# First layer's projection and S5 stream: earlier preparation, z first in block 0, halo copies on another engine

**Profiler page.** One profiled execution on the slowest core, in us unless ns is written; L12 is line 12 of the kernel. 1 busy time (PEld: TensorE's weight loads), 2 busy tenths in 40 slices (PEclk: granted clock), 3 DMA queues, 4 the chain that ended last, 5 costly groups with the idle time before them and its releaser, 6 DMA issues.

```text
span 2466.3 us, 36101 instructions; the slowest of 8 cores (2422.6 to 2466.3 us)
## 1 busy us (share of the span) xinstructions
PE 2003.0 (81%) x11428; PEld 944.3 (38%) x11428; DVE 1182.6 (48%) x1831; ACT 858.2 (35%) x1288; POOL 882.7 (36%) x1090
## 2 busy tenths in 40 slices
PE   1377777346998998989969999973698997989897
PEld 0243443212443443434424444432344443444343
DVE  2878777575545545422165333335353453354322
ACT  1247766222623514311033333214343342343211
POOL 1513331054443534422223415434444343345231
PEclk8689988757999999999969999985799998999999
DMA  5357554357998988998744557643789988989896
GB/s 118 58 112 145 123 98 101 91 164 131 143 158 128 146 141 142 135 131 127 123 82 132 160 144 193 172 142 94 142 144 167 200 153 151 185 161 158 138 152 126
DMA packets 236680, 339.82 MB, mean 138 GB/s; under 512 B 74528, under 2 KB 126368, under 8 KB 233936
## 3 DMA queue, kind: packets, MB, share of 16 engines
q0 software_dynamic: 100080, 206.16, 54.4%
q1 hardware_dynamic: 136416, 131.35, 17.7%
HBM read 483.11 MB, written 60.42 MB: 220 GB/s over the span
## 4 chain that ended last, share of the span: by engine, by line
PE 67%; DVE 14%; DMA 6%; issue 5%; ACT 4%; POOL 2%; SPq 1%; DVEq 1%; ACTq 0%; POOLq 0%
PE f_ps L1251 23%; PE f_ps L1264 12%; PE v_pv L2294 9%; PE f_ps L1238 8%; PE q_pq L2040 4%; DMA a_V<-d_V 2%; DVE p_acc L529 2%; PE p_pb L427 2%; DVE f_hn L1348 2%; DMA p_cw<-p_conv 1%; SPq L2424 1%; DMA v_w<-p_vg 1%; PE p_pb L422 1%; PE q_pq L2034 1%; DMA p_wx<-p_wx 1%
## 5 line engine op out<-in xcount | busy, mean ns | idle before, releaser
L1251 PE MATMUL f_ps<-f_hn,f_w 128*128 128x512 bf16 x2816 | 646.7, 387 | 59.9 <-DVE f_hn L1348 59.9
L1251 PEld LDWEIGHTS f_ps<-f_hn,f_w 128*128 128x128 bf16 x2816 | 275.1, 99 | 387.2 <-issue 88.0
L1149 POOL DMA_DIRECT2D f_w<-p_gu x352 | 189.2, 538 | 457.1 <-PE f_ps L1251 388.0
L1264 PE MATMUL f_ps<-f_aT,f_w 128*128 128x512 bf16 x1408 | 313.9, 381 | 0.0
L1332 DVE TENSOR_TENSOR f_aT<-f_sg,f_ps 128x512 bf16<-128x512 f32 x176 | 121.0, 687 | 378.8 <-PE f_ps L1251 351.5
L2294 PE MATMUL v_pv<-v_w,hnT 128*128 128x512 bf16 x1024 | 242.7, 385 | 11.0 <-DVE hnT L2118 10.2
L1303 ACT ACTIVATE f_sg<-f_ps 128x512 f32<-128x512 f32 x176 | 105.2, 598 | 332.7 <-PE f_ps L1251 332.3
L1264 PEld LDWEIGHTS f_ps<-f_aT,f_w 128*128 128x128 bf16 x1408 | 137.1, 98 | 162.6 <-issue 5.3
L1336 DVE TENSOR_TENSOR hT<-f_ps,hT 128x512 f32<-128x512 f32 x64 | 44.3, 692 | 238.2 <-PE f_ps L1264 238.2
L2294 PEld LDWEIGHTS v_pv<-v_w,hnT 128*128 128x128 bf16 x1024 | 98.6, 99 | 140.5 <-issue 32.6
L1149 POOL DMA_DIRECT2D f_w<-p_dn x128 | 68.9, 539 | 184.1 <-PE f_ps L1264 118.4
(11 more groups left out here) (334 smaller groups left out, 3133.6 us busy)
## 6 DMA issues: line engine op xcount, KB each, us to landing
f_w<-p_gu POOLq DMA_DIRECT2D x352, 256.0 KB, 6.2
f_w<-p_dn POOLq DMA_DIRECT2D x128, 352.0 KB, 9.6
f_w<-p_out POOLq DMA_DIRECT2D x64, 256.0 KB, 7.0
p_wide<-p_wide POOLq DMA_DIRECT2D x12, 1024.0 KB, 12.1
p_wx<-p_wx POOLq DMA_DIRECT2D x48, 256.0 KB, 6.5
f_w<-p_out POOLq DMA_DIRECT2D x64, 192.0 KB, 4.9
p_xT<-xT SPq DMA_DIRECT2D x4, 2048.0 KB, 18.5
hT<-xT SPq DMA_DIRECT2D x4, 2048.0 KB, 10.4
```

Of the source, the lines that this page charges most:

```text
L1149: g.dma_start(out=ring[n % R][:, 0:k, :].rearrange("p k f -> p (k f)"), in_=src).then_inc(*w_in[n % R].inc())
L1251: ins = t_.matmul(ps[m % 3][:], w[:, k, :], hn[:, k, :], start=(k == 0), stop=(k == KT - 1))
L1264: ins = t_.matmul(ps[(dt_ + 2) % 3][:], w[:, k, :], aT[:, f, :], start=(f == 0), stop=(f == FT - 1))
```

**Timings so far.**

| | before |
|---|---|
| time, median of 3 | 2467.85 us (2465.36 to 2767.36) |
| profiled execution, its own time | 2467.84 us |
| its span in the profile, slowest core | 2466.3 us |
| spans of the eight cores | 2422.6 to 2466.3 us |
| TensorE busy over the span | 2003.0 us (81%) |
| VectorE busy | 1182.6 us (48%) |
| ScalarE busy | 858.2 us (35%) |
| GpSimd busy | 882.7 us (36%) |
| mean granted clock of TensorE, slowest core | 0.901 |

**Reference program.**

```python
hn = rmsnorm(h, norm_mix_g[0])
proj = hn @ ev_in_w[0]
u, z, xbc, dt_raw = split_cols(proj, (512, 1024, 1536, 16))
y_a = s5_mixer(u, ...)     # 32 groups of 16 channels, 64 complex states each
y_b = ssd_mixer(z, xbc, dt_raw, ...)
# in ssd_mixer: a causal depthwise conv of width 4, then SiLU
y = lax.conv_general_dilated(x, w[:, None, :], window_strides=(1,), padding=[(3, 0)],
                             feature_group_count=ch) + b
xbc = jax.nn.silu(y)
# in s5_mixer: constants of the layer, computed once
step = exp(log_step); a = exp(lam * step)          # complex
k = (a - 1) / lam; bb = k * b                      # complex
xs = associative_scan(a, bb @ u); y = Re(c @ xs) + d_skip * u
```

**Change tried.** The convolution's weights `p_cw` become a tile of the caller and are loaded with the S5 constants. The plan begins with seven S5 steps, then four steps of the projection, then spreads the rest of PREP over 32 projection steps; SyncE's program follows the same plan, so the S5 constants are issued ahead of x. The load of the GLU weights moves to PREP step 8. In block 0 the first four z units come ahead of the first x units, and the normalization of block 1 moves to the units x 4 to 7. ScalarE reads the unshifted tap (k = 3) with its bias straight from PSUM, behind the copy to `xr`; VectorE adds taps 0 to 2. The halo copies go to GpSimd, and `acc` has three buffers.

```diff
@@ p_units
     for b in range(NB):
+        if b == 0:
+            seq += [("z", 0, t) for t in range(4)]
         seq += [("x", b, f) for f in range(4)]
-        seq += [("z", b, t) for t in range(4)]
+        if b > 0:
+            seq += [("z", b, t) for t in range(4)]
         seq += [("x", b, f) for f in range(4, 8)]
@@ project_stream
-    cw = C.sbuf("p_cw", [128, 12, 5], F32)
+    cw, cw_in = T["conv"], C.cw_in
-    acc = C.sbufs("p_acc", 2, [128, 512], F32)
+    acc = C.sbufs("p_acc", 3, [128, 512], F32)
@@ norm_steps
-        if kind == "z" and j < 4:
+        if kind == "z" and j < 4 and b > 0:
             return [(3 + j / 10, b + 1)]
+        if kind == "x" and 4 <= j < 8 and b == 0:
+            return [(3 + (j - 4) / 10, b + 1)]
@@ sp
         nc.sync.dma_start(out=xT[:], in_=xv[:, :, 0:512]).then_inc(*x_in.inc())
-        nc.sync.dma_start(out=cw[:], in_=I["p_conv"]).then_inc(*cw_in.inc())
@@ pool, in each step, behind the weight loads
+            m, kind, b, ft = unit(st, 1)
+            if kind == "x":
+                it = b * 12 + ft
+                if it == 0:
+                    g.wait_ge(*zeroed.at(0))
+                if it >= 3:
+                    g.wait_ge(*tapped.at(3 * (it - 3) + 2))
+                if it >= 12:
+                    g.wait_ge(*halo_out.at(it - 12))
+                g.tensor_copy(xr[it % 3][:, 0:3], halo[:, ft, :]).then_inc(*halo_in.inc())
+                g.wait_ge(*x_copied.at(it))
+                g.wait_ge(*halo_in.at(it))
+                g.tensor_copy(halo[:, ft, :], xr[it % 3][:, 512:515]).then_inc(*halo_out.inc())
@@ act
-        s.wait_ge(*cw_in.at(0))
...
-                    s.copy(xr[it % 3][:, 3:515], bank[:]).then_inc(*p_out.inc())
+                    s.copy(xr[it % 3][:, 3:515], bank[:]).then_inc(*x_copied.inc())
+                    if it == 0:
+                        s.wait_ge(*cw_in.at(0))
+                    if it >= 3:
+                        s.wait_ge(*x_silu.at(it - 3))
+                    s.activation(acc[it % 3][:], bank[:], AF.Identity, bias=cw[:, j, 4:5],
+                                 scale=cw[:, j, 3:4]).then_inc(*p_out.inc())
...
-            m, kind, b, ft = unit(st, 2)
-            if kind == "x":
-                it = b * 12 + ft
-                s.wait_ge(*halo_in.at(it))
-                s.wait_ge(*p_out.at(m))
-                if it >= 2:
-                    s.wait_ge(*x_silu.at(it - 2))
-                s.activation(acc[it % 2][:], xr[it % 3][:, 0:512], AF.Identity, bias=cw[:, ft, 4:5],
-                             scale=cw[:, ft, 0:1]).then_inc(*acc_begun.inc())
@@ dve
-        v.wait_ge(*cw_in.at(0))
-        v.wait_ge(*zeroed.at(0))
             m, kind, b, ft = unit(st, 3)
             if kind == "x":
                 it = b * 12 + ft
-                v.wait_ge(*acc_begun.at(it))
-                for k in range(1, 4):
-                    ...
+                if it == 0:
+                    v.wait_ge(*cw_in.at(0))
+                v.wait_ge(*p_out.at(m))
+                v.wait_ge(*halo_in.at(it))
+                for k in range(3):
+                    v.scalar_tensor_tensor(acc[it % 3][:], xr[it % 3][:, k:k + 512], cw[:, ft, k:k + 1], acc[it % 3][:],
+                                           ALU.mult, ALU.add).then_inc(*tapped.inc())
+                    if k < 2:
+                        v.wait_ge(*tapped.at(3 * it + k))
-            m, kind, b, ft = unit(st, 1)
-            if kind == "x":
-                ...
-                v.tensor_copy(xr[it % 3][:, 0:3], halo[:, ft, :]).then_inc(*halo_in.inc())
-            m, kind, b, ft = unit(st, 2)
-            if kind == "x":
-                ...
-                v.tensor_copy(halo[:, ft, :], xr[it % 3][:, 512:515]).then_inc(*halo_out.inc())
@@ s5_stream, sp
         nc.sync.dma_start(out=gb[:], in_=I["p_glu_b"]).then_inc(*gb_in.inc())
+        nc.sync.dma_start(out=T["conv"][:], in_=I["p_conv"]).then_inc(*C.cw_in.inc())
@@ s5_stream, pool
-        g.dma_start(out=gw[:], in_=I["p_glu_w"]).then_inc(*gw_in.inc())
         for q in range(PREP):
+            if q == 8:
+                g.dma_start(out=gw[:], in_=I["p_glu_w"]).then_inc(*gw_in.inc())
@@ layer0_projections
-    plan, done = [], 0
+    plan, done = [1] * 7 + [0] * 4, 7
     need = {PREP + 24 * b: 4 + C.u_out_index[b] + 3 for b in range(NB)}
-    for p in range(n_p):
+    prep_units = 32
+    for p in range(4, n_p):
         plan.append(0)
-        want = (p + 1) * n_s // n_p
+        q = p - 3
+        if q <= prep_units:
+            want = 7 + (PREP - 7) * q // prep_units
+        else:
+            want = PREP + (n_s - PREP) * (q - prep_units) // (n_p - 4 - prep_units)
         while done < want and need.get(done, 0) <= p + 1:
```

More of the change, by code:

```diff
@@ L267, in p_units, with project_stream @@
     return seq
-def project_stream(C):
+def project_stream(C, T):
     nc, I = C.nc, C.I
@@ L288, in project_stream @@
     pt = C.psum("p_pt", [128, 512], F32)
-    x_in, cw_in, wdt_in = C.event("p_x_in", dma=True), C.event("p_cw_in", dma=True), C.event("p_wdt_in", sw=True)
+    x_in, wdt_in = C.event("p_x_in", dma=True), C.event("p_wdt_in", sw=True)
     wide_in, wx_in = C.slots("p_wide_in", 2, sw=True), C.slots("p_wx_in", 4, sw=True)
@@ L294, in project_stream @@
                                                                      "p_mm", "p_out")
-    zeroed, halo_in, halo_out, acc_begun, tapped, x_silu, x_turned, x_staged = C.events(
-        "p_halo_zeroed", "p_halo_in", "p_halo_out", "p_acc_begun", "p_tapped", "p_x_silu", "p_x_turned", "p_x_staged")
+    zeroed, halo_in, halo_out, x_copied, tapped, x_silu, x_turned, x_staged = C.events(
+        "p_halo_zeroed", "p_halo_in", "p_halo_out", "p_x_copied", "p_tapped", "p_x_silu", "p_x_turned", "p_x_staged")
     units = p_units()
@@ L463, in act @@
                         s.wait_ge(*xc_stored[it % 3].at(store_of(it - 3)))
-                s.activation(xc[it % 3][:], acc[it % 2][:], AF.Silu).then_inc(*x_silu.inc())
+                s.activation(xc[it % 3][:], acc[it % 3][:], AF.Silu).then_inc(*x_silu.inc())
             m, kind, b, j = unit(st, 1)
@@ L1063, in layer0_projections @@
     C.utok = C.sbuf("utok", [128, 2, 32, 4, 16], BF16)
-    proj, n_p = project_stream(C)
+    T["conv"] = C.sbuf("p_cw", [128, 12, 5], F32)
+    C.cw_in = C.event("p_cw_in", dma=True)
+    proj, n_p = project_stream(C, T)
     s5, n_s = s5_stream(C, T)
-    plan, done = [], 0
+    plan, done = [1] * 7 + [0] * 4, 7
     need = {PREP + 24 * b: 4 + C.u_out_index[b] + 3 for b in range(NB)}
-    for p in range(n_p):
+    prep_units = 32
+    for p in range(4, n_p):
         plan.append(0)
-        want = (p + 1) * n_s // n_p
+        q = p - 3
[3 more added lines that the diff above has]
+            want = PREP + (n_s - PREP) * (q - prep_units) // (n_p - 4 - prep_units)
         while done < want and need.get(done, 0) <= p + 1:
```

**Estimate beforehand.** The prediction took VectorE to bound the beginning of the first stage, and the order of waits its steady part. Its terms, 23 + 3 + 11 = 37 us off 2467.85, gave about 2431 us, range 2409 to 2453.

**After the run.** The edit saved 1.2% of the run time.

The ratio of the changed kernel's time to that of the kernel before is 0.9881, 95% interval 0.9865 to 0.9897: 29 us less (25 to 33), about 2438 us for 2467.5. The plain median of its six executions, 2528.68 us, is no measure of it, since in three of them the cores of one die ran at a granted clock of 0.79 to 0.83 and the comparison leaves such executions out.

What follows compares the result with a forecast made beforehand.

Steps and rivals of the forecast that it cites:

- What bounds the start: Start of the first stage: VectorE bounds it; from 80 to 100 us projections wait for taps standing behind preparation in VectorE's order.
- 23 us of preparation: First stage, VectorE: preparation steps 4 to 6, 55.4 to 78.5 us, leave the place before step 7; all 23 us gained.
- 3 us for ScalarE's Sin and table loads: First stage, ScalarE: Sin and its table loads leave the place between the square and the first normalization; 3 us, an estimate.
- Steps 0 to 6 in VectorE's idle time: Start of the first stage: with small constants ahead of x, preparation steps 0 to 6 fit into VectorE's idle time.
- 11 us for the halo copies: First stage's convolution: the halo copies take VectorE 18.3 us; 11 of the 18 us counted as gained by moving them.
- a wait less: First stage's convolution: unshifted tap read from PSUM leaves ScalarE's work about as it was, takes a wait out of the chain.
- The strongest way to the slower side: GpSimd waits for ScalarE's copies, S5's scan for GpSimd; 1 us lost in each of 48 units, about 2480 us; slower 0.03.

**Why the prediction was right, and where its terms were not.**

The kernel became 29 us faster (ratio 0.9881, interval 0.9865 to 0.9897); 37 us were forecast, 2431 us with a range of 2409 to 2453, and about 2438 us came. The main cause is that the first seven steps of the S5 preparation now run on VectorE while x loads. VectorE was busy 2.0 of the first 40 us and is now busy 24.1. With the seven steps put behind the projection's first four instead, and x issued ahead of the S5 constants, the ratio was 0.9999 (0.9969 to 1.0029), although z still came first, the halo copies were still on GpSimd, and the first normalization and the first projection came only 0.6 us later than in the changed kernel.

- **What bounds the start: right.** The prediction said that VectorE, not TensorE, sets the beginning, and that the preparation in its order holds the projections up. Two runs show it from both sides. With the preparation behind x the first projection started 9 us earlier than in the kernel before, TensorE then stood still from 60 to 80 us, and nothing was gained. With the S5 steps spread evenly over the plan the first projection started 3 us later than in the kernel before, and the stage ended 34.9 us earlier.
- **23 us of preparation, counted in full, and 3 us for ScalarE's Sin and table loads: the sum came near by luck.** The new order without the new convolution shortened the stage by 23.8 us, for 26 forecast. But the early gain was larger: S5 preparation step 7 began 34.6 us earlier. Of these, 24.8 us lie between the first normalization and step 7, which bears the 23 out. The other 9.8 us are the first normalization itself, for which 3 were counted. The reason given, preparation that leaves the place between x and the normalization, was right, and its size was not: in the kernel before, the normalization began 19.1 us after x had landed, behind ScalarE's wait for the convolution's weights and steps 0 to 3 on ScalarE and VectorE; in the run with all seven steps behind it, it began 10.1 us after. Against this the prediction counted no loss behind step 7, and 10.8 of the 34.6 us were gone by the stage's end; no run shows where.
- **Steps 0 to 6 in VectorE's idle time: nearly.** They ran until 40 us, while the scale for the first normalization was ready at 29.3 us (median core), so the preparation and not x now sets when that normalization begins. x had landed 11.2 us earlier, because GpSimd's first S5 operation holds the weight loads back from 5.3 to 13.7 us, which the prediction did not see. Little of that shows: with x landing at 30.3 us and no preparation ahead of it, the normalization began at 40.4 us, for 39.8 in the changed kernel. It matters in another way. With the weight loads put ahead again, x, issued behind the S5 constants, landed at 37.5 us, the normalization waited for it until 47.6 us, and the stage was 9.4 us longer.
- **11 us for the halo copies: the size fits the stage, the cause only in part.** The new convolution was worth 10.9 us of stage on top of the new order; in total time the two kernels differ by 3 us, within the interval. With the copies put back on VectorE, the tap still from PSUM, 4.2 us of the 10.9 were lost by the stage's end, and some 9 us by the total time. By the stage, the other 6.7 belong to the tap from PSUM and the third buffer, for which the prediction named a wait less and counted nothing: VectorE's wait for ScalarE's first term fell from 17.6 to 1.7 us. The total time does not bear this division out, so that the copies carry only a part is likely and not shown.
- **The terms were added as if they were independent.** Alone the new order is worth 23.8 us and the new convolution 17.2 us of stage; together they give 34.7, and not 41. Some of what is counted twice is the start: the new convolution alone also ends ScalarE's first wait, for the convolution's weights, and brought the first normalization 2.7 us earlier. The rest fits two changes which relieve the same engine, VectorE; no run takes it apart further.
- **Block 0's lead is not the gain.** Block 0 ended 39 us earlier, the stage 35 us on the median core. Spreading the S5 steps evenly moved block 0's end by 11.3 us, and the stage's end by 0.2 us: the plan moves work between blocks, and only the stage's end counts.
- **The strongest way to the slower side did not come.** GpSimd does wait for ScalarE now (64.1 us of its idle time end with ScalarE's copy), but that did not cost the stage: with the halo copies back on VectorE it was 4.2 us longer and not shorter.

That the time fell by 29 us and the median core's stage by 35 leaves 5 us that no run explains. The stages behind are unchanged and scatter by up to 19 us between profiles (median core, 1987.6 to 2006.2 us), so this stays open. Whether the four early z units alone are worth anything, whether the later load of the GLU weights is, and whether holding the projection's weights back still longer would pay, was not tried.

**What to carry to other kernels.**

Look for the engine that is full right behind the first large load and ask which of its work needs only small inputs: put those loads ahead of the large one, and that work into the wait. Look at what the new order does to the queues as well: here the small loads put ahead, with the weights beside them, let the large one land 7 us later than before, and only an operation that happened to hold back the weight loads kept 9 us of the 35 from being lost. A sum that comes out does not confirm its terms: here one was a third of what was measured, and a loss that was not counted made up for it. Judge such a reordering by the end of the stage and not by the first instructions or the first block, and do not add the gains of two changes that relieve the same engine.

**What the runs showed of the hardware.**

A VectorE operation of 128x16 elements took 3.5 us where its neighbours take 0.2. VectorE in the changed kernel (start us, us, engine, line, operation, tiles):

```profile
9.25 0.18 DVE L228 SCALAR_TENSOR_TENSOR s_scratch<-s_scratch 128x16 f32<-128x16 f32 x1
9.53 3.53 DVE L229 TENSOR_SCALAR s_scratch<-s_scratch 128x16 f32<-128x16 f32 x1
13.17 0.18 DVE L230 SCALAR_TENSOR_TENSOR s_scratch<-s_scratch 128x16 f32<-128x16 f32 x1
```

It ends at 13.06 us; GpSimd's operation on 128x2048 elements ran from 9.43 to 13.03 us. With that operation moved behind the weight loads, where it ran from 26.84 to 30.52 us, the same instruction took 0.17 us, and one that now fell beside the operation took 3.44 us, where its neighbour took 0.23:

```profile
10.44 0.17 DVE L229 TENSOR_SCALAR s_scratch<-s_scratch 128x16 f32<-128x16 f32 x1
...
26.82 0.23 DVE L670 TENSOR_TENSOR s_scratch<-s_scratch 128x64 f32<-128x64 f32 x1
27.15 3.44 DVE L671 TENSOR_TENSOR s_scratch<-s_scratch 128x64 f32<-128x64 f32 x1
```

The large products of S5 preparation steps 7 to 10 behave alike. VectorE in the kernel before, beside GpSimd's operations and, from 93 us, without them:

```profile
80.09 3.32 DVE L743 TENSOR_TENSOR s_scratch<-s_scratch 128x1024 f32<-128x1024 f32 x1
83.51 3.57 DVE L744 TENSOR_TENSOR s_scratch<-s_scratch 128x1024 f32<-128x1024 f32 x1
...
93.33 1.23 DVE L744 TENSOR_TENSOR s_scratch<-s_scratch 128x1024 f32<-128x1024 f32 x1
```

In the changed kernel VectorE does these products while GpSimd is idle (eight of the twelve take about 1.2 us before GpSimd starts at 56 us), and the twelve take 18.4 us instead of 24.1. These are 5.7 us of VectorE's time that the change does not name; how much of them reaches the end of the stage was not measured. The Trainium skill states in "SBUF — State Buffer", section "SBUF: two separate sides", that VectorE operations of some kinds and GpSimd operations take a shared pair of ports as an exclusive lock, and that the one which comes second waits for the whole instruction. The trace agrees: 3.53 us for 0.17, and an end 0.03 us behind that of GpSimd's operation.
